# Weight chunks of the up and down projections: issued by one queue, or in turn by the queues of SyncE and ScalarE

**Trace summary.** One profiled execution on the slowest core, in us unless ns is written; L12 is line 12 of the kernel. 1 busy time (PEld: TensorE's weight loads), 2 busy tenths in 40 slices (PEclk: granted clock), 3 DMA queues, 4 the chain that ended last, 5 costly groups with the idle time before them and its releaser, 6 DMA issues.

```text
span 673.2 us, 6901 instructions; the slowest of 8 cores (663.5 to 673.2 us)
## 1 busy us (share of the span) xinstructions
PE 506.8 (75%) x2686; PEld 243.1 (36%) x2686; DVE 93.5 (14%) x178; ACT 90.1 (13%) x193; POOL 8.9 (1%) x22
## 2 busy tenths in 40 slices
PE   6999999997979889665666666666756656666556
PEld 4756847633928466121222112112212212211112
DVE  4814314340201010000000000000000000000000
ACT  2635425350102011000000000000000000000000
POOL 0010000000000000000000000000000000000000
PEclk9999999999999999999989999999899999999999
DMA  8999999999999999999999999999999999999991
GB/s 248 337 336 341 331 339 342 342 344 336 333 344 343 342 340 329 339 340 347 344 331 345 336 346 341 339 341 334 339 349 340 343 336 336 342 336 346 335 306 53
DMA packets 31791, 221.66 MB, mean 329 GB/s; under 512 B 3472, under 2 KB 3728, under 8 KB 5264
## 3 DMA queue, kind: packets, MB, share of 16 engines
q1 hardware_dynamic: 31760, 221.23, 96.7%
HBM read 220.95 MB, written 0.26 MB: 329 GB/s over the span
## 4 chain that ended last, share of the span: by engine, by line
SPq 57%; PE 20%; DMA 20%; issue 2%; DVE 1%; ACT 1%; DVEq 0%; ACTq 0%
SPq L271 56%; DMA ring<-w_front 14%; PE ps L736 6%; DMA ring<-w_back 5%; PE ps L747 3%; PE ps L751 3%; PE ps L750 3%; PE ps L899 1%; PE ps L900 1%; PE ps L901 1%; DMA x_rows<-x_rows_in 1%; PE ps L768 1%; PE ps L812 1%; SPq L277 0%; SPq L268 0%
## 5 line engine op out<-in xcount | busy, mean ns | idle before, releaser
L736 PE MATMUL ps<-ring,x_rows 128*64 128x512 f32 x768 | 188.8, 610 | 107.4 <-DMA ring<-w_back 86.2
L736 PEld LDWEIGHTS ps<-ring,x_rows 128*64 128x64 f32 x768 | 55.8, 137 | 231.6 <-issue 231.6
L736 PE MATMUL ps<-ring,y 128*64 128x128 f32 (+2 forms) x640 | 90.2, 426 | 34.4 <-DMA ring<-w_back 34.4
L736 PE MATMUL ps<-ring,xT_own 128*64 128x512 f32 (+1 forms) x448 | 93.8, 565 | 13.7 <-DMA ring<-w_front 13.7
L736 PEld LDWEIGHTS ps<-ring,y 128*64 128x64 f32 x640 | 41.4, 136 | 82.1 <-issue 77.3
L736 PEld LDWEIGHTS ps<-ring,xT_own 128*64 128x64 f32 x448 | 31.6, 137 | 71.6 <-issue 69.1
L747 PE MATMUL ps<-w_parts,xh 128*128 128x512 f32 x96 | 39.0, 406 | 4.5 <-DVE w_parts L504 4.5
L750 PE MATMUL ps<-w_parts,xh 128*128 128x512 f32 x96 | 38.2, 398 | 0.0
L751 PE MATMUL ps<-w_parts,xl 128*128 128x512 f32 x96 | 38.1, 397 | 0.0
L504 DVE TENSOR_TENSOR w_parts<-ring,w_parts 128x512 fp32r<-128x512 f32 x48 | 31.8, 689 | 29.1 <-ACT w_parts L363 29.0
L363 ACT ACTIVATE w_parts<-ring 128x512 fp32r<-128x512 f32 x48 | 28.6, 630 | 29.3 <-PE ps L751 17.3
(11 more groups left out here) (149 smaller groups left out, 250.1 us busy)
## 6 DMA issues: line engine op xcount, KB each, us to landing
ring<-w_back SPq DMA_DIRECT2D x111, 1024.0 KB, 34.0
ring<-w_front SPq DMA_DIRECT2D x96, 1024.0 KB, 33.4
x_rows<-x_rows_in SPq DMA_DIRECT2D x4, 512.0 KB, 11.1
ring<-w_back SPq DMA_DIRECT2D x2, 512.0 KB, 29.5
x_rows<-x_own_in SPq DMA_DIRECT2D x1, 512.0 KB, 32.0
out_part<-early SPq DMA_DIRECT2D x1, 256.0 KB, 2.1
early<-pos_in SPq DMA_DIRECT2D x1, 128.0 KB, 7.6
small<-small_in SPq DMA_DIRECT2D x1, 92.5 KB, 2.5
```

The lines of the kernel that those rows point to most:

```text
L736: done = pe.matmul(dst(h), feat(k, h), w[:, a:a + width], start=k == 0, stop=k == k_end - 1)
```

**Starting point.**

| what | value |
|---|---|
| time, median of 3 runs | 682.79 us (680.18 to 684.48) |
| span of the profiled execution, slowest core | 673.2 us (cores from 663.5 to 673.2) |
| PE busy | 506.8 us, 75% of the span |
| ACT busy | 90.1 us, 13% |
| moved by the DMA engines | 221.66 MB, mean 329 GB/s |
| time of the packets on the one queue used for data | 96.7% of 16 engines' span |
| chain that ended last | issue on the sync queue 57%, PE 20%, DMA 20% |
| weight chunk, issue to landing, median | 34.0 us |

**Task.**

```python
xn = rms_norm(x, norm_mix)
proj = xn @ w_in                     # q, k, v, gates of both branches
h_a = mlstm(...)                     # 4 heads
h_b = moba_attention(...)            # 8 heads
merged = sigmoid(g_A) * (h_a @ w_branch_a) + sigmoid(g_B) * (h_b @ w_branch_b)
x = x + merged @ w_out
hn = rms_norm(x, norm_mlp)
x = x + jnp.square(jax.nn.relu(hn @ w_up)) @ w_down
```

**Change tried.** From chunk 128 on (the third block of the up projection) ScalarE issues the even chunks and SyncE the odd ones. Both wait for `used` as before. ScalarE's issues stand in its instruction stream ahead of the evacuation of each block: before the evacuation of block b it issues its chunks up to those whose slots are free once block b is used. ScalarE's wait for the factor of the second norm (`x2_inv`) stands after its first three issues.

```diff
+SHARED_FROM = FIRST["up"] + 16
...
                 if c < 4:
 
                     sp.dma_start(x4[:, :, c, :], x_in[c]).then_inc(x_landed[c], 16)
+                if c >= SHARED_FROM and c % 2 == 0:
+                    continue
                 if c >= RING:
                     sp.wait_ge(used, c - RING + 1)
...
-            act.wait_ge(x2_inv, 1)
+            def bring_even(first, last):
+
+                for c in range(first, last, 2):
+                    act.wait_ge(used, c - RING + 1)
+                    act.dma_start(ring[:, c % RING, :], w_back[c - N_FRONT]).then_inc(landed[c % RING], 16)
+
+            at = SHARED_FROM
             for b in range(N_UP):
+                upto_c = min(N_CHUNKS, FIRST["up"] + 8 * b + 8 + RING)
+                bring_even(at, upto_c)
+                at = upto_c
+                if b == 0:
+                    act.wait_ge(x2_inv, 1)
                 act.wait_ge(used, FIRST["up"] + 8 * b + 8)
                 if b >= 2:
                     act.wait_ge(u_made, b - 1)
                 act.activation(relu[:, b % 2, :], ps[:, 2 + b % 2, :], ACT.Relu, scale=x2_r[:, 0:1]).then_inc(relu_made, 1)
+            bring_even(at, N_CHUNKS)
```

**Predicted.** The prediction took the transfer of weights to bound the kernel, so a second queue gains 0; 682.8 us plus about 1 us for one more chunk at the end gave about 684 us, range 677 to 691.

**Effect.** Slower: a run takes 0.71% more time than it did.

| what | before | after |
|---|---|---|
| time, median of 7 runs each | 680.71 us (678.72 to 684.48) | 685.31 us (684.54 to 687.22) |
| ratio, 95% interval | | 1.0071 (1.0045 to 1.0096) |
| span of the profiled execution | 673.2 us | 684.4 us |

The kernel became 0.71% slower, 4.8 us of 680.71 (3.1 to 6.5 by the interval). The two spans differ by 11.2 us, more than that, so part of it is no work of the change. The unchanged front shows it: chunk 111, the last of `w_out`, had landed 366.1 us after the start in the profile of before and 372.6 us in that of after (medians of the 8 cores).

The account below looks back on a forecast made before the run.

Parts of the forecast that it names:

- What bounds the kernel: the transfers, and a second queue finds no idle time in them: From 400 to 600 us DMA engines are always busy at 340 to 341 GB/s; 80 chunks need 246 us either way, gain 0.
- SyncE's issues are not what holds the engines back: On the sync queue each issue lasts 2.7 to 3.1 us, the pace of a chunk; removing the issuer's wait gains 0.
- Forty issues on ScalarE cost nothing: ScalarE has 2 to 3 us of work in 100, and each evacuation has 12 us before PE needs what follows.
- Chunks from two queues should land in pairs: At the end PE has up to one more chunk to multiply after the last landing: about 1 us, at most 2.4.
- the 14 slots of the ring full of transfers: A second queue may put all 14 slots in flight, but the engines have no idle time for it to fill.
- The price of one more chunk: At the end the last one and a half chunks took 3.67 us, so one more costs at most 2.4 us.
- The way to a faster end: From 655 us lagging engines carry the last 11 us; if evened out, some 8 us go: 675 us (faster by over 1%: 0.15).

**Why the prediction was right in its total and wrong in one step.**

The kernel became 0.71% slower, 4.8 us, because the two queues bring the last of the 1 MB weight chunks out of order. TensorE must take the chunks in their order, and at its last wait it still has 9 to 11 of them to multiply (15.7 to 20.8 us of matmuls) instead of 2 (3.7 us). It ends 6.85 us after the first half of the last chunk has landed (the second half lands 1.25 us later), instead of 2.55 us. That is 4.3 us, most of the loss. With the last 32 chunks back on one queue and the up projection still on two, the 6.85 us went back to 2.54 us and the kernel took 0.9971 of the time before; with only those 32 on two queues it was 6.69 us, and the ratio 1.0054.

**What bounds the kernel: the transfers, and a second queue finds no idle time in them. Right.** The DMA engines were busy for 0.99 to 1.00 of the time before and after, and from the landing of chunk 111, the last before the up projection, to that of the first half of chunk 207, the last of all, it took 298.26 us with the change and 297.02 us without. With two queues in the up or in the down projection alone it took 296.6 and 296.7 us, with all 80 chunks on two queues but the even ones held back 296.8 us, and with one queue, ScalarE's, 298.2 us. So the 1.2 us do not follow the number of queues. The Trainium skill says the same in "DMA: Bandwidth & Descriptors", section "Issuing engines are not separate DMA queues": transfers started by different engines run on the same 16 DMA engines and interleave, and only the sequencer's time to issue is saved. The trace agrees with the first half: 335 to 337 GB/s with two queues, 336 GB/s with one in the same execution.

**SyncE's issues are not what holds the engines back. Right.** Their 57% of the chain that ended last is a queue pushing back: it fell to 12% when the second queue came, an issue near the end then lasted 0.33 us, and nothing was gained. The prediction gave each issue before the change 2.7 to 3.1 us. From the up projection on they lasted 0.4 to 9.8 us on core 5, and only their mean, 3.07 us, is the pace of a chunk.

**Forty issues on ScalarE cost nothing. Right.** With all eighty chunks issued by ScalarE the ratio was 1.0007, and in neither kernel did TensorE wait for an evacuation by ScalarE between 400 and 640 us.

**"Chunks from two queues should land in pairs", so that PE has one more chunk at the end, about 1 us and at most 2.4. Wrong, and this is the step that failed.** The even chunks landed 18 to 24 us, six to eight chunks, ahead of an odd one that TensorE needed first. When ScalarE issued its first one, chunk 128, SyncE's queue held eleven unfinished chunks, and the new one did not go behind them: on core 4 it was complete 11.9 us later, at 399.46 us, with eight of the eleven still to land, and chunk 127, which SyncE could issue only at 396.53 us, was complete at 444.95 us. It stays so, as each queue gets half of the pace and ScalarE's has few chunks in it: an even chunk landed 15.8 us after its issue, an odd one 40.8 us after. What had been some ten chunks in one line became some seven odd ones in a long line (40.8 us at one per 6.2 us) and two or three even ones in a short one (15.8 us at the same pace), with the other even ones lying in the ring unread. The forecast had the 14 slots of the ring full of transfers; they were in part full of chunks that had come too early. The price of one more chunk was misread too: the 3.67 us were 16 matmuls, two chunks and not one and a half, so a chunk costs 1.75 to 1.94 us and not 2.4. With that price the step would still have given under 2 us.

That the two queues get half each, however much stands in either, shows best where the queues are unequal. In the kernel in which ScalarE issued every chunk from 128 on, SyncE's queue (q1) held nine to six unfinished chunks from 400 to 420 us and ScalarE's (q10) two or three. Core 6 moved as much from the one as from the other (packets, MB, share of the 16 engines):

```profile
q1 hardware_dynamic: 463, 3.40, 52.3%
q10 hardware_dynamic: 466, 3.42, 48.1%
```

The Trainium skill has a rule that fits in "DMA: Bandwidth & Descriptors", section "Queues, rings and completion order": each DMA engine goes round between the queues that have work for it, a packet of each at a time. The trace agrees with the turns, by these 463 and 466 packets; it does not show their order on one engine.

**Why it costs only at the end.** TensorE needs 1.75 to 1.94 us for a chunk at the full clock and one arrives every 3.1 us, so it catches up whatever is late in the middle. On all cores the start of the sharing put off chunk 127 by 19 us (it landed 69.1 us after chunk 111, where it was 50.5 us before the change), and with two queues in the up projection alone the same delay (68.6 us) left no loss. At the end nothing comes after. There the odd chunks of core 4 arrive every 2.5 us, 665.24 and 667.69 us for chunks 199 and 201, and each releases itself and an even one, 3.5 us of matmuls. So its last 19 us are bounded by TensorE and no longer by the transfers.

**The total.** The forecast was 684 us, 1.2 us more than the 682.79 us known then. The runs that gave the ratio have 685.31 and 680.71 us. The level hid the error: the forecast of the change was too small by a factor of four, and the time lies near it because the two medians moved too. The way to a faster end, two queues evening out the DMA engines that lag, did not happen: the 16 parts of an odd chunk landed over 15 to 29 us, where it was 5 to 17 us before (medians of the cores).

**The clock is a companion, not the cause.** The long waits and the bursts of 16 matmuls after them go with a granted clock of 0.85 from 400 to 500 us, between the levels of 2.4 and 1.2 GHz, where it was 0.98 before. In the middle that cost nothing that shows: the kernel with every chunk from 128 on issued by ScalarE was at 0.75 there (core 6), and its ratio was 1.0007. In the slowest core's last 19.3 us the clock was 1.00. On cores 2 and 3 the same 88 matmuls ran at 0.93 and 0.92 and took 20.6 and 20.8 us instead of 19.2, which is part of their later end, some 0.4 us in the mean over the cores. In the kernel with the even chunks held back it fell to 0.53 for 3.5 us after the last wait, and that cost its slowest core about 1.7 us (10.52 us for work that took 8.8 us elsewhere).

**What stays open.** Two queues in the up projection alone made the kernel 0.29% faster (0.12 to 0.45%), and no run shows why. Part of it is that the cores end closer together: over the runs the mean of the eight cores fell from 669.9 to 669.1 us and the slowest core from 672.9 to 671.1 us, and slowest and fastest lie 4.1 us apart instead of 5.8 us. In the full change the 4.3 us and the measured 4.8 us agree within the interval. The kernel with the even chunks held back lost less (1.3 us, 0 to 2.6) than its later end of PE (2.7 us) would give. There too the cores lie closer together, 4.6 us apart: their mean rose by 1.9 us, the slowest by 1.1 us. What brings them together is not known.

**What to carry to other kernels.**

In this kernel a second queue beside a full one was not more bandwidth but a way past the line: what was issued on it was served in turn with what waited on the first, so a stream that is consumed in order came out of order, by 18 to 24 us. If two queues must share such a stream, look at what the consumer still has to do at its last wait, and give the last pieces back to one queue. Here the last 32 chunks went back, and from the last odd chunk before them on every chunk landed in order again; fewer were not tried. Ask of each delay whether work follows that can absorb it: 19 us late in the middle cost nothing here, 16 us or more of unfinished work at the end cost over 4.

**What the runs showed of the hardware that was not expected.**

The 16 parts of a chunk landed close together on ScalarE's queue and far apart on SyncE's, in one and the same stretch: 3.2 us between first and last for even chunks, 20 us for odd ones (medians of the cores). When every chunk from 128 on went through ScalarE's queue the spread was 2.6 us for all, where it was 10.3 us before the change, and the long end in which a few DMA engines carry on alone was gone. The kernel with all of them on ScalarE, stretches of core 6:

```profile
400.00:500.00 100.00, 76.63 (x264) 23.52 (x262) 5.70 (x9) 2.75 (x4) 0.74 (x2) 0.75 0.93 315
...
655.00:660.00 5.00, 2.39 (x11) 0.57 (x8) 0.00 (x0) 0.00 (x0) 0.00 (x0) 1.00 0.98 341
660.00:665.00 5.00, 3.41 (x16) 1.14 (x16) 0.00 (x0) 0.00 (x0) 0.00 (x0) 1.00 1.02 315
```

The DMA share stays near 1 up to 665 us, where it was 0.32 and 0.10 on core 5 before. It was paid for at the handover, where it was 0.93 over 100 us, 7 us of all engines. The share fell between 440 and 460 us (0.73 and 0.63 by 10 us), when SyncE's last chunk finished: chunk 127 had landed at 451.7 us. It looks as if the fast DMA engines ran dry while the lagging ones finished the old queue. That, and that the lag belongs to a queue's history and can be cleared by such a pause, is an inference from this one kernel and not shown. The sum was nil, 1.0007.
